# Hybrid decoder layer: routing and the first gather moved into the output projection, expert blocks gathered by a token list

### Which function is being tuned?

```python
# D_MODEL 1024, SEQ 512, 16 experts in 4 groups, top group, top 2 experts in it, D_EXPERT 512, all float32
h = rmsnorm(x, norm1_g)
x = x + mixer_sublayer(h, ...)          # three gated branches, last step: m @ w_o
h = rmsnorm(x, norm2_g)
t = h.reshape(-1, d)
grp_prob = softmax(t @ w_grp + b_grp);  g_p, g_idx = top_k(grp_prob, 1)
exp_logits = (t @ w_exp + b_exp).reshape(n_tok, 4, 4)
sel = exp_logits of the chosen group;   e_val, e_idx = top_k(sel, 2)
e_w = softmax(e_val) * g_p              # gate[token, expert]
for e in range(16):
    hid = silu(t @ w1[e]) * (t @ w3[e])
    out = out + gate[:, e:e + 1] * (hid @ w2[e])
x = x + out
return rmsnorm(x, final_g)
```

### What was edited?

- The router logits are computed from the unnormed rows `m` (`turn_mid`), with `norm2_g` multiplied into the router weights and the root factor applied to the logits. Tiles 0 to 2 are routed, ranked and turned to one-hots while the fourth tile of the output projection runs; the fourth follows alone.
- The gather for experts 0 and 1 runs for tiles 0 to 2 first; the fourth tile's share is added in quarters, each split into halves as it ends.
- Blocks of experts 2 to 15 are read by indirect DMA from `h2_dram` by a list of tokens, which TensorE sums from one-hots of the rank times the token number. The scatter to `spread_rows`, and its zero fill, are gone.
- GpSimd makes the low halves of three of the four w1 pieces of expert 0.
- Weights of experts 0 and 1 are read with 2 KB rows. `norm2_g` is a ninth parameter row. Positions and gate weights are worked out later.
- At the last expert, `hid_of` stands before one `moe_lo`, and 4 and 5 dummy matmuls stand around the last `turn_hid`.

```diff
+    w1_first, w3_first = (w.rearrange("l e (k p) n -> (l e) p k n", p=P) for w in (moe_w1, moe_w3))
...
-                  ("lru_ba", 8), ("lru_bx", 8), ("lru_lambda", 8), ("pool_scale", 4)):
+                  ("lru_ba", 8), ("lru_bx", 8), ("lru_lambda", 8), ("pool_scale", 4), ("norm2_g", 8)):
...
-            for at in range(0, SLOTS, SEQ):
-                n_rows = min(SEQ, SLOTS - at)
-                pool.dma_start(spread_dram[at:at + n_rows, :], flat_x[0:n_rows, :]).then_inc(s("spread_filled"), 16)
...
-            for k in range(2):
-                for t in range(TT):
-                    nc.gpsimd.indirect_dma_start(out=spread_dram[:, :],
-                                                 out_offset=bass.IndirectOffsetOnAxis(ap=pos_i[:, k, t:t + 1], axis=0),
-                                                 in_=h2_nat[t], in_offset=None).then_inc(s("spread"), 16)
+            for t in range(TT - 1):
+                store_h2(t)
+            first_lo(1)
+            first_lo(2)
+            store_h2(TT - 1)
+            first_lo(3)
+            pool.wait_ge(s("h2_stored"), 16 * TT)
...
+            pool.wait_ge(s("table_in"), 1)
-            def load_block(b):
-                pool.dma_start(block_rows[b % 2], spread_blocks[b]).then_inc(s(f"block_in{b % 2}"), 16)
+            def load_block(b, token_at):
+                nc.gpsimd.indirect_dma_start(out=block_rows[b % 2], out_offset=None, in_=h2_dram[:, :],
+                                             in_offset=bass.IndirectOffsetOnAxis(ap=token_at, axis=0),
+                                             bounds_check=SEQ - 1, oob_is_err=False).then_inc(s(f"block_in{b % 2}"), 16)
...
+            dve.wait_ge(s("router_in"), 64)
+            g2 = cols[:, ROWS["norm2_g"]:ROWS["norm2_g"] + KD]
+            V.tensor_tensor(w_r[:, :, :], w_r[:, :, :], g2.unsqueeze(2).to_broadcast([P, KD, 20]), MUL).then_inc(s("w_r_scaled"), 1)
...
+            # VectorE, after the output projection (early: tiles 0 to 2, late: tile 3)
+            logits_of(2)
+            choose_group(early)
+            choose_expert(early, 0)
+            choose_expert(early, 1)
+            V.tensor_tensor(routed16[:, early, :], rt[:, 10, early, :], rt[:, 11, early, :], ADD).then_inc(s("routed"), 1)
+            x_mid(3)
+            slots_of(early, slice(0, (TT - 1) * NE))
             moe_lo(i0, 0, c0, 0)
+            inverse_root(3)
+            h2_of(3)
+            logits_of(3)
+            choose(3)
+            h2_lo(3)
+            slots_of(late, slice((TT - 1) * NE, (TT + 1) * NE))
...
+            for q in range(4):
+                sel_lo(q)
+                if q:
+                    dve.wait_ge(s("pool_lo"), q)
+                    dve.sem_inc(lo_made, 1)
...
             # last_body
-                for k in range(3):
+                for k in range(2):
                     moe_lo(i1, e, c1, k)
                 hid_of(e, i1 + 4, turn)
+                moe_lo(i1, e, c1, 2)
                 hid_lo(e)
                 moe_lo(i1, e, c1, 3)
...
             # TensorE, second half of the output projection
                         if t == 1:
-                            turn_h2(0)
+                            turn_mid(0)
                         elif t == 2:
-                            route(0)
-                            turn_h2(1)
+                            turn_mid(1)
+                            route(0)
+                            turn_mid(2)
+                            route(1)
                     sub[0] += 4
-                    route(1)
-                    turn_h2(2)
-                    turn_h2(3)
-                    route(2)
-                    route(3)
+                    ranks_of(range(TT - 1), 0, False)
+                    turn_mid(3)
...
+            def list_tokens():
+                pe.wait_ge(s("rank_hot"), 1)
+                pe.wait_ge(s("token_of"), 1)
+                for i in range(2 * TT):
+                    ins = T.matmul(ps[:, 3, 0:NE], rank_hot[:, i // TT, i % TT, :], token_of[:, i // TT, i % TT, :],
+                                   start=(i == 0), stop=(i == 2 * TT - 1))
+                ins.then_inc(s("listed"), 1)
...
+            def keep_busy(n):
+                for _ in range(n):
+                    T.matmul(ps[:, 7, :], y_hi[:, 0, 0:P], y_hi[:, 1, :], start=True, stop=True)
...
-            gather(0)
-            gather(1)
+            gather(0, range(1))
+            route(3)
+            gather(0, range(1, TT - 1))
+            gather(1, range(TT - 1))
+            ranks_of(late, 1, True)
+            for q in range(4):
+                gather_late(q)
             w1_of(0, False, i0, 0, first=True)
+            list_tokens()
             w3_of(0, False, i0, 0, 4, first=True)
...
+            keep_busy(4)
             turn_hid(last)
+            keep_busy(5)
             pe.wait_ge(s("hid_lo"), NE)
```

More of the change, by code:

```diff
@@ L36 @@
 SLOTS = (NE + EXTRAS) * P
+BLOCKS = 32
+NOBODY = SEQ
 WINDOWS = (2, 4, 8, 16)
@@ L150, in trunk @@
         pos_rel = sb("pos_rel", [P, 2, TT])
-        pos_two = sb("pos_two", [P, 2, TT])
         tick = sb("tick", [P, 1], F16)
+        tokens = sb("tokens", [P, TT], I32)
+        table = sb("table", [P, BLOCKS], I32)
+        table_row = sb("table_row", [P, 2, 2, TT], I32)
+        slot_token = sb("slot_token", [P, 1], I32)
+        token_no = sb("token_no", [P, TT])
+        rank_of = sb("rank_of", [P, 2, TT])
+        rank_hot = sb("rank_hot", [P, 2, TT, P], F16)
+        token_of = sb("token_of", [P, 2, TT, NE], F16)
         eps_col = sb("eps_col", [P, 1])
-        xtra = sb("xtra", [1, 8, NE])
         xtra_n = sb("xtra_n", [1, 8])
@@ L158, in trunk @@
         m_rows = m[:, :].rearrange("p (t d) -> p t d", d=D)
+        rows = sg[0:NROWS, 0, 0:P]
+        xtra = sg[0:1, 0, P:2 * P].rearrange("p (a e) -> p a e", e=NE)
         mt = m[:, :].rearrange("p (k s) -> p k s", s=SEQ)
@@ L163, in trunk @@
         block_rows = [flat["td"][:, 0:D], flat["td"][:, D:2 * D]]
-        h2_t = [flat["tc"][:, i * D:(i + 1) * D].rearrange("p (k s) -> p k s", s=P) for i in range(2)]
+        x_t = [flat["tc"][:, i * D:(i + 1) * D].rearrange("p (k s) -> p k s", s=P) for i in range(2)]
         hid = flat["tb"][:, 0:DE]
@@ L173, in trunk @@
         logit = sg[:, 3, 0:20 * TT].rearrange("p (t e) -> p t e", e=20)
-        slot_tab = sg[:, 0, 0:NE * TT].rearrange("p (b t) -> p b t", t=TT)
+        lg, eg = logit[:, :, 0:NG], logit[:, :, NG:20]
+        slot_tab = sg[:, 0, 0:2 * TT].rearrange("p (b t) -> p b t", t=TT)
         one_hot = h_hi[:, 4:4 + TT, 2 * P:4 * P]
@@ L229, in half_bank, with quarter_bank, quarter_of @@
             return ps[:, 4 + 2 * h:6 + 2 * h, :].rearrange("p a (k s) -> p (a k) s", s=2 * P)
-        def half_of(tokens, h):
-            return tokens[:, 4 * h:4 * h + 4, 0:2 * P]
+        def quarter_bank(q):
+            return ps[:, 4 + q, :].rearrange("p (k s) -> p k s", s=2 * P)
+        def quarter_of(tokens, q):
+            return tokens[:, 2 * q:2 * q + 2, 0:2 * P]
         def block_bank(h):
@@ L349, in body @@
                     down_chunk(c1 + 4 + i, turn, e - 1, i)
-            with sp.Fori(1, NE - 1) as e:
+            body(1, w1_first, w3_first)
+            with sp.Fori(2, NE - 1) as e:
                 body(e)
@@ L491, in _ @@
             with pool.If(n_extra > 0):
+                pool.wait_ge(s("pool_step"), 4)
+                for k in range(2):
+                    for t in range(TT):
+                        nc.gpsimd.indirect_dma_start(out=table_dram[:, :],
+                                                     out_offset=bass.IndirectOffsetOnAxis(ap=table_row[:, 1, k, t:t + 1], axis=0),
+                                                     in_=tokens[:, t:t + 1], in_offset=None).then_inc(s("tabled"), 16)
+                pool.wait_ge(s("tabled"), 16 * 2 * TT)
+                pool.dma_start(table[:, :], table_dram.rearrange("(r b) o -> r (b o)", b=BLOCKS)).then_inc(s("tabled"), 16)
+                pool.wait_ge(s("tabled"), 16 * (2 * TT + 1))
                 nc.gpsimd.tensor_tensor(tick[:, :], ones16[:, 0:1], ones16[:, 0:1], MUL).then_inc(s("ticks"), 1)
@@ L704, in _ @@
             c0, i0 = MIX_CHUNKS, MIX_SUBS
+            square_of(0)
             root_of(0)
+            h2_hi(0)
+            square_of(1)
             root_of(1)
-            copy_h2_t(0)
-            h2_hi(0)
+            copy_x_t(0)
+            h2_hi(1)
+            square_of(2)
             root_of(2)
-            copy_h2_t(1)
-            h2_hi(1)
+            copy_x_t(1)
+            h2_hi(2)
+            copy_x_t(2)
+            for k in range(3):
+                moe_hi(i0, 0, c0, k)
+            square_of(3)
+            copy_x_t(3)
             root_of(3)
-            h2_hi(2)
-            copy_h2_t(2)
+            moe_hi(i0, 0, c0, 3)
             h2_hi(3)
-            copy_h2_t(3)
-            for k in range(4):
-                moe_hi(i0, 0, c0, k)
+            act.wait_ge(s("eps_made"), 1)
```

(172 more changed lines are left out.)

262 lines of the change are left out of this document (129 added, 133 removed).

### Where does the old version spend its time?

How to read it: one execution, slowest core, us unless ns; L and a number is a source line. 1 busy time by engine, 2 the same in 40 slices (tenths; PEclk the granted TensorE clock), 3 DMA queues, 4 the chain that set the end, 5 groups by cost and what they waited for, 6 DMA issues and landing times.

```text
span 814.3 us, 9753 instructions
## 1 busy us (share of the span) xinstructions
PE 768.3 (94%) x3515; PEld 641.0 (79%) x3515; DVE 568.8 (70%) x677; ACT 450.6 (55%) x536; POOL 42.6 (5%) x77
## 2 busy tenths in 40 slices
PE   5999999999999999999999959999999999999970
PEld 4888888888888888888888859788888888888850
DVE  5617475235479747497355575999999999999965
ACT  6421344223356244666123453788888888888842
POOL 1100100000000000000000004000000000000021
PEclk9999999999999999999999979999999999999985
DMA  9723899533331432314326107999999999999845
GB/s 338 236 65 104 284 361 320 197 104 104 103 104 52 130 103 95 113 52 156 103 78 238 47 10 308 378 408 416 414 420 416 417 411 414 418 413 390 338 155 207
DMA packets 51122, 191.71 MB, mean 235 GB/s; under 512 B 3464, under 2 KB 6144, under 8 KB 42640
## 3 DMA queue, kind: packets, MB, share of 16 engines
q1 hardware_dynamic: 43120, 148.65, 48.4%
q0 software_dynamic: 7808, 42.56, 14.3%
q10 hardware_dynamic: 160, 0.05, 0.0%
HBM read 176.56 MB, written 30.41 MB: 254 GB/s over the span
## 4 chain that ended last, share of the span: by engine, by line
PE 93%; DVE 3%; DMA 2%; ACT 1%; issue 1%; ACTq 0%; POOL 0%; POOLq 0%; DVEq 0%
PE ps L1285 29%; PE ps L1287 29%; PE ps L1286 29%; PE ps L1448 2%; PE ps L1439 1%; PE ps L1440 1%; PE ps L1456 1%; DVE w_lo L840 1%; DMA raw<-expert_rows,pos_i 1%; DMA rows<-in_lru_lambda_dram 1%; PE ps L1291 1%; DVE m L1264 0%; ACTq L270 0%; ACT w_hi L509 0%; ACT y_hi L702 0%
## 5 line engine op out<-in xcount | busy, mean ns | idle before, releaser
L840 DVE TENSOR_TENSOR w_lo<-raw,w_hi 128x1024 fp32r<-128x1024 f32 (+1 forms) x275 | 328.3, 1219 | 181.9 <-ACT w_hi L509 174.8
L509 ACT ACTIVATE w_hi<-raw 128x1024 fp32r<-128x1024 f32 (+1 forms) x275 | 287.9, 1059 | 225.1 <-PE ps L1287 222.3
L1285 PE MATMUL ps<-w_hi,h_hi 128*128 128x512 f32 x448 | 178.6, 399 | 2.0 <-DVE h_lo L1164 1.4
L1287 PE MATMUL ps<-w_hi,h_lo 128*128 128x512 f32 x448 | 175.8, 392 | 0.0
L1286 PE MATMUL ps<-w_lo,h_hi 128*128 128x512 f32 x448 | 175.6, 392 | 0.0
L1285 PE MATMUL ps<-h_hi,w_hi 128*128 128x512 f32 x448 | 174.5, 389 | 1.0 <-DVE h_lo L887 1.0
L1286 PE MATMUL ps<-h_lo,w_hi 128*128 128x512 f32 x448 | 174.3, 389 | 0.0
L1287 PE MATMUL ps<-h_hi,w_lo 128*128 128x512 f32 x448 | 174.3, 389 | 0.0
L1285 PEld LDWEIGHTS ps<-w_hi,h_hi 128*128 128x128 f32 x448 | 84.9, 189 | 19.0 <-DVE h_lo L1164 1.6
L1287 PEld LDWEIGHTS ps<-w_hi,h_lo 128*128 128x128 f32 x448 | 84.8, 189 | 18.2
L1285 PEld LDWEIGHTS ps<-h_hi,w_hi 128*128 128x128 f32 x448 | 84.1, 188 | 18.9 <-issue 1.2
(11 more groups left out here) (223 smaller groups left out, 560.4 us busy)
## 6 DMA issues: line engine op xcount, KB each, us to landing
raw<-in_moe_w_dram SPq DMA_DIRECT2D x96, 1024.0 KB, 8.0
raw<-in_w_in_dram SPq DMA_DIRECT2D x28, 1024.0 KB, 5.2
expert_rows<-tc POOLq DMA_DIRECT2D x15, 512.0 KB, 7.8
td<-spread_rows POOLq DMA_DIRECT2D x14, 512.0 KB, 8.2
raw<-in_w_b_out_dram SPq DMA_DIRECT2D x4, 1024.0 KB, 5.0
raw<-in_w_o_dram SPq DMA_DIRECT2D x4, 1024.0 KB, 5.1
m<-in_x_dram SPq DMA_DIRECT2D x4, 512.0 KB, 5.3
raw<-in_w_a_out_dram SPq DMA_DIRECT2D x2, 1024.0 KB, 24.7
```

Of the source, the lines that this page charges most:

```text
L509: nc.scalar.activation(w_hi[:, dst_slot, 0:cols_n, :], src, ACT.Copy).then_inc(hi_made, 1)
L840: V.tensor_tensor(w_lo[:, slot, 0:n, :], src, w_hi[:, slot, 0:n, :], SUB).then_inc(lo_made, 1)
L1285: T.matmul(o, a_hi, b_hi, start=start, stop=False)
L1287: return T.matmul(o, a_lo, b_hi, start=False, stop=stop)
```

### How long did it take before?

| what | value |
|---|---|
| median of 3 runs | 815.78 us |
| the profiled execution: its time / its span | 815.79 / 814.3 us |
| TensorE busy | 768.3 us (94%) |
| VectorE, ScalarE, GpSimd busy | 568.8, 450.6, 42.6 us |
| TensorE in the chain that ended last | 93% |
| mean granted TensorE clock from 480 to 500 us / from 500 to 780 us (tenths of full speed as shares) | 0.70 / 1.00 |
| start to start of two 128x512 matmuls in the experts (510.36, 510.59, 510.82 us) | 0.227 us |
| start to start of two 128x256 matmuls of the gather | 0.24 us |
| DMA share and rate from 600 to 700 us | 1.02, 415 GB/s |

### What was expected?

TensorE was taken to set the time, its matmuls nearly gapless: 815.8 - 5 (middle) + 0.5 (token list) - 2.5 (clock) - 1.1 (order) + 0.5 (parameter row) = 808.2, stated as 808 us, range 804 to 813.

### Did it help?

Change in run time: -0.91%.

The kernel after takes 807.99 us (median of 4 runs, 807.41 to 809.50), the kernel before 815.48 us (4 runs, 814.85 to 817.33). The ratio is 0.9909, with a 95% interval of 0.9888 to 0.9930: 7.5 us faster. The profiled execution after took 807.41 us with a span of 805.7 us, 8.6 us under the span before.

A forecast was written before the change was run, and what follows sets the result against it.

The forecast's parts named there:

- The sum of the middle: Between output projection and first expert: gathering three tiles while the fourth is routed saves 5 us; listing the tokens costs 0.5.
- 48 of the 64 gather matmuls hide the chain of the fourth tile: Middle: 11.7 us of gather matmuls cover VectorE's norm and routing of the fourth tile; about 1.5 us late one-hot wait stays.
- these matmuls cost 0.243 us each: Middle: the 48 gather matmuls that hide the chain take 11.7 us at 0.243 us each.
- the wait for the early routing gets shorter: Before the gather: TensorE's 4.9 us wait for the routing chain becomes a shorter one for the early routing, size not given.
- The token list: Listing the tokens for the block reads costs 0.5 us.
- the main risk that was named against the forecast: Indirect reads of blocks 2 and 3 land late, 5 us; with other losses 818 us; slower had chance 0.06.
- The end: After the last expert's up projections: dummy matmuls holding the clock save 2.5 us, the product's earlier place 1.1 us.
- 2.5 us for the clock: Last down projection: dummy matmuls fill TensorE's waits and should hold the clock, saving 2.5 us.
- 1.1 us for the order: Last expert: the hidden tile's product now precedes a 1.2 us weight split that it sat behind, saving 1.1 us.
- The ninth parameter row: At the kernel's start: loading a ninth parameter row costs 0.5 us.

### Why was the prediction right in its number and wrong in how it came about?

**What caused the gain.** The change won 7.5 us (815.48 to 807.99 us). About 5 us of it come from the gather of the first two experts, and not from hiding the routing: its weight loads now read consecutive elements, so its matmuls start 0.12 us apart at full clock and 0.213 us at half clock, in place of 0.24 us at either. Undone alone in the kernel after, with the weights' row order that belongs to it, this costs 4.9 us (812.94 us). It needs the second half of the change, blocks gathered by a token list instead of a scatter to DRAM: with the layout alone the kernel before became 7.2 us slower (823.01 us), and in its trace TensorE waited 7.3 us for rows that the scatter had not delivered; with the scatter left out as well it took 809.92 us. The other 2.5 us come from the end: the order of one product and the dummies, alone on the kernel before, gave 812.97 us.

**The sum of the middle (forecast: 5 us saved, 0.5 us for the token list).** The first expert started 4.3 us sooner, counted from the first projection matmul, so the size was nearly met. That is luck: the saving was forecast from the overlap, and came from the layout, which the prediction gave no price. Three steps of it can be judged apart.

- That 48 of the 64 gather matmuls hide the chain of the fourth tile held: its one-hot was waited for 1.1 us (forecast 1.5).
- That these matmuls cost 0.243 us each failed. This was taken as the price of a 256-column matmul; it was the price of its strided weight load. The trace of before held the hint: the spacing stayed at 0.24 us when the granted clock rose from 0.52 to 1.00 at about 492 us, so it was not TensorE's clock that set it. With consecutive elements the 64 matmuls took 11.2 us of starts in place of 15.6.
- That the wait for the early routing gets shorter failed: it was 4.75 us, against 4.93 us before. The three weight splits on GpSimd, which the prediction gave no price, held VectorE: two operations of 0.21 us took 2.31 and 2.25 us while GpSimd subtracted. The wait also took the clock: it was 0.50 from 478 to 490 us, so the fourth tile's router product took 3.44 us instead of 1.86. With the splits on VectorE the wait was 0.64 us and the kernel took 802.32 us.

The 4.3 us add up so in the two traces, work that was only moved left out: 4.4 us saved in the gather, 2.1 us saved in TensorE's waits between the output projection and the first expert (8.3 to 6.2 us in all), and 2.1 us lost again, as the fourth tile's transposes and router product ran at half clock (4.9 us, and 2.8 us in the kernel with the splits on VectorE). So moving the routing, as shipped, bought next to nothing in itself. From the first projection matmul to the first expert it was 484.7 us before, 479.6 us with the faster gather alone and no scatter, 480.4 us with the whole change, and 473.6 us with the whole change but the splits on VectorE. The kernels' times say the same: 809.92 us with the faster gather and without the scatter, less 2.5 us for the end, make 807.4 us, where the whole change takes 808.0; freed of GpSimd's splits, the same overlap is worth about 5 us. This last comparison adds up differences of separate kernels, and is an estimate.

The stall of VectorE behind GpSimd is the rule of the Trainium skill, "SBUF — State Buffer", section "Who interferes with whom": a VectorE instruction with two inputs in SBUF and a GpSimd instruction that reads SBUF exclude each other for the whole instruction. The trace agrees, down to the exceptions: during the third subtraction, 483.94 to 486.31 us, a reduction with one input took 0.16 us at 485.53, and the next operation, with two inputs, took 0.62 us instead of 0.22 and ended at 486.34. For the gather, "Advanced Engine Details and Errata", section "SBUF Cachelines" of the Trainium skill says that reads run at full speed where successive ones fall into the same 16 bytes; every eighth float32 is 32 bytes apart. The weight loads' records, 0.34 us strided and 0.19 us consecutive at full clock in the kernels here, fit that.

**The token list (0.5 us).** With its eight matmuls in between, from the last matmul of w1 (501.22 us) to the second of w3 (501.98 us) are 0.76 us, against 0.45 us for two spacings elsewhere: 0.3 us. TensorE never waited for a block read by the list, the main risk that was named against the forecast.

**The end (2.5 us for the clock, 1.1 us for the order).** The order gave 1.1 us, as forecast: the last down projection starts 1.1 us sooner, with dummies or without. Its starts span 2.8 us less than in the trace of before, but that trace is a bad case: without dummies the span was 8.14, 6.96, 6.94 and 5.39 us in four kernels, with them 5.34 to 5.38 us in four. So the 2.5 us was read from one trace, and is near the most that the dummies can give. A term behind it was missing too: the store of the last rows took 3.15 us in place of 2.04. So 2.5 us arrived instead of 3.6. For the dummies alone almost nothing arrived: without them the kernel took 808.28 us, in trace 1.6 us slower in the matmuls and 1.1 us quicker in the store.

**The ninth parameter row (0.5 us).** Not seen: the first projection matmul started at 15.4 to 17.1 us in four kernels with it and at 16.3 to 16.7 us in four without.

### What carries over to other kernels?

Before work is put beneath other work, ask what sets the spacing of that other work: here the spacing of the gather's matmuls did not change with the clock, and was set by their weight loads, whose layout was worth more than the overlap. Work given to GpSimd is not free while VectorE runs a dependent chain: a subtraction of 2.3 us there costs the chain 2.1 us. And a faster stage should be tried together with what feeds the next one: the faster gather alone lost 7 us to rows that came by DMA. In the trace of before these had time to spare (loads issued at 507.02 us, 8.2 us to landing as the median, TensorE there at 519.70: about 4.5 us, an estimate); with the faster gather alone the loads were issued at 516.12 us, 9.1 us later, and TensorE was there at 516.8.

### What did the runs show of the hardware?

- The weight load of every eighth float32 holds a 128x256 matmul at 0.24 us from start to start at full clock and at half clock; with consecutive elements it is 0.12 and 0.213 us.
- VectorE operations with two inputs in SBUF stood still for the whole of a GpSimd subtraction (0.21 us became 2.31 and 2.25 us); one with a single input ran through (0.16 us).
- After a wait of 4.75 us TensorE stayed at half clock until 490 us, although it was busy from 478 us on; after one of 0.64 us it kept the full clock (and lost it for 3 us, in the same kernel, behind a wait of 2.56 us: 0.50 from 488 to 491 us). A wait of 1.14 us ahead of the late gather was followed by full clock in the kernel after (1.00 from 492 to 501 us), and by half clock in the one with the strided layout (0.50 from 500 to 503 us).
- How soon the granted clock falls after the same waits differs between executions: behind waits of 1.89 and 1.41 us it stayed at full for the last down projection in one trace, and fell for part of it in two others.
- A 256 KB store of rows to DRAM took 2.94 to 3.15 us where it was issued 4.2 us behind an indirect fetch, and 2.02 to 2.04 us where it was 5.8 us or more behind it (four traces each).
